# First modulation in plain fp32 on four 32-column strips, tokens loaded first, early projection tiles placed one by one between modulation units

## The chip, the cores and the metric

The kernel runs as one program on all 8 cores of one Trainium2 chip, each core working on its own 64 of the 512 latent tokens in the later stages and repeating the shared stages. The metric is the device time of the slowest core in microseconds (us), as the median of several runs. TensorE (PE) multiplies, VectorE (DVE) and ScalarE (ACT) compute elementwise, GpSimd (POOL) helps them, and SyncE (SP) issues most transfers.

## The reference

One layer of a diffusion backbone. What matters here is its opening:

```
c_act  = silu(c), cc_act = silu(c_ctx)
sh1, sc1, ... = split(c_act @ w_ada + b_ada, 6)        # the same for cc_act
h  = rmsnorm(x)   * norm1_g * (1 + sc1)  + sh1         # 512 latent tokens
hc = rmsnorm(ctx) * norm1_g * (1 + csc1) + csh1        # 256 context tokens
parts = split(h @ w_in), cparts = split(hc @ w_in)
```

All is fp32, the model width is 2048. The first modulation is the part of `c_act @ w_ada` that gives sh1 and sc1: 4096 columns for two vectors. Mixers, output projection, an expert layer with gathered rows and a last norm follow; the change leaves them alone.

## The kernel before, in words

Weights come in units of 1 MB: 128 partitions by four k-tiles of 512 columns. The first modulation has 8 chunks of 512 columns, each of 4 units (32 units, `("mod", n)`). A chunk of even number gives the shifts and the next one the scales of one quarter (four k-tiles) of h, so two chunks complete a quarter. The input projection has heavy blocks `("heavy", s)`, each one unit of `w_in` and four tiles: block s of the first four needs quarter s of h and all 768 tokens. TensorE multiplies at full accuracy by parts: a factor is split into a rounded high part and a remainder, and three products (high by high, low by high, high by low) are summed (`feature_tile`, L154 to L156 for 512 latent tokens, L160 to L162 for 256 context tokens).

`OPENING` is the written-out order of the 36 units. Heavy blocks 0 and 1 stand behind chunks 3 and 5, blocks 2 and 3 behind chunk 7. The same order rules all engines:

- SP loads unit i into stage i mod 4 (L371) once unit i-4 has been read by the splits; tokens are loaded in quarters behind units 3 and 7 (L377, L378).
- ScalarE rounds the unit to its high part (L436), GpSimd (L412, columns from 1408) and VectorE (L581, the columns before) subtract to get the low part. There are three pairs of buffers; the third pair borrows the tiles `h_own_parts` and `light_parts`, so the profile shows products under those names too.
- TensorE multiplies the 4 columns of `c_parts` (high and low parts of both vectors) with high and low parts of the unit: 8 products a unit (L668, L669) into one row group. A finished chunk is copied by ScalarE (L442) and turned into columns by four small products with `pair_sum` (`turn_row`, L635).
- VectorE adds the bias (L559), makes the gain (L563), scales the tokens (L569) and, after ScalarE has shifted and rounded them (L448), makes h's low part (L574).
- The squares of the tokens (L431 on ScalarE, sums on VectorE, L550) end in a plain fp32 product with ones (`sum_squares`, L626 and L627). A plain fp32 product shows as two instructions in the profile.

From block 4 on, ScalarE (L472) and VectorE (L597) split each heavy unit, with light units for the core's own tokens (L480, L418, L689, L690) and the second modulation on VectorE (L609, L612) woven in; ScalarE evicts finished banks (L503) and stores them.

Of the kernel before, what the change touches and what calls it, by code (L numbers as in the profile page):

```python
# [25 lines left out]
F32 = mybir.dt.float32  # L26
# [8 lines left out]
P = 128  # L35
# [42 lines left out]
HEAVY_AFTER = {3: (0,), 5: (1,), MOD1_CHUNKS - 1: (2, 3)}  # L78
OPENING = [unit for c in range(MOD1_CHUNKS)
           for unit in [("mod", 4 * c + u) for u in range(4)] + [("heavy", u) for u in HEAVY_AFTER.get(c, ())]]  # L80
STAGES = 4
assert len(OPENING) % STAGES == 0


def place(s):

    return OPENING.index(("heavy", s)) if s < 4 else len(OPENING) + s - 4


def parts_at(i):  # L90

    return (i + 2) % 3 if i < len(OPENING) else i % 2


assert [parts_at(place(s)) for s in (2, 3)] == [0, 1] and len(OPENING) % 2 == 0


# [194 lines left out]
def modulation_and_input_projection(nc, k, dram):  # L292
# [9 lines left out]
    with ExitStack() as ctx:  # L302
# [5 lines left out]
        stage = k.stage + [take(UNIT) for s in range(2, STAGES)]  # L308
        stage_in = k.stage_in + [sem(f"win_in{s}") for s in range(2, STAGES)]
        own = sb("h_own_parts", [P, KT, 2 * OWN], F32R)  # L310
        light = take(LIGHT_STAGES, LIGHT)
        l_parts = sb("light_parts", [P, 2, LIGHT], F32R)
        l_hi, l_lo = l_parts[:, 0], l_parts[:, 1]

        w_hi, w_lo = (w + [t[:].rearrange("p a n -> p (a n)")] for w, t in ((k.w_hi, own), (k.w_lo, l_parts)))
        acc, bias = take(2, 512), sb("mod2_bias", [1, 2, 512])
        b_ada, g1 = sb("b_ada0", [P, ADA1]), sb("norm1_g", [P, KT])
        csig, craw, parts = sb("c_sig", [P, KT, 2]), sb("c_raw", [P, KT, 2]), sb("c_parts", [P, KT, 4], F32R)
        pair_sum = sb("pair_sum", [4, 2])
# [5 lines left out]
        row = lambda c: out[c % 2][0:4, :]  # L325
# [3 lines left out]
        names = ("small small_too c_sig c_act c_hi c_parts ones sq sqd ss ln rstd mod_lo mod_used row col mod gain g h_hi h_lo "  # L329
# [6 lines left out]
        CUT = 1408  # L336
        MOD1_PLACES = [i for i, (kind, _) in enumerate(OPENING) if kind == "mod"]
        chunk_end = {i: n // 4 for i, (kind, n) in enumerate(OPENING) if kind != "heavy" and n % 4 == 3}
        shift_of = lambda t: t // 4 * 8 + t % 4
        KINDS = ((0, SEQ), (SEQ, TOK))  # L340
        last = END - 1
        STATS = 8
        X_AFTER = {3: (0, 1), 7: (2, 3)}

        LATER = {0: 3}
        gained = {chunk_end_place: c // 2 for chunk_end_place, c in chunk_end.items() if c % 2}

        def wait_read(eng, i):

            kind, n = OPENING[i]  # L350
            eng.wait_ge(kz["lo"], i + 1)
            if kind == "mod":
                eng.wait_ge(z["mod_lo"], n + 1)

        def wait_multiplied(eng, i):

            if i >= 0:
                kind, n = OPENING[i]
                if kind == "mod":
                    eng.wait_ge(z["mod_used"], n + 1)  # L360
                else:
                    plan.wait_used(eng, kz, n)

        @block.sync
        def _(sp):
            sp.dma_start(craw[:], dram["c"]).then_inc(z["small"], 16)
            for i, (kind, n) in enumerate(OPENING):
# [4 lines left out]
                if i == 1:  # L372
                    for dst, name in ((b_ada, "b_ada"), (g1, "norm1_g"), (k.ident, "ident"), (pair_sum, "pair_sum")):
                        sp.dma_start(dst[:], dram[name]).then_inc(z["small_too"], 16)
                for n in X_AFTER.get(i, ()):
                    quarter = slice(n * KT // 4, (n + 1) * KT // 4)
                    sp.dma_start(k.x[:, quarter, 0:SEQ], dram["x"][:, quarter]).then_inc(s_x[n], 16)  # L377
                    sp.dma_start(k.x[:, quarter, SEQ:TOK], dram["ctx"][:, quarter]).then_inc(s_x[n], 16)  # L378
            for s in range(4, slots + 2):
                if s < 6:  # L380
                    wait_read(sp, END - STAGES + s - 4)
                else:
                    sp.wait_ge(kz["lo"], place(s - 2) + 1)
                load_heavy(sp, k, dram, s)
                for a in MOD2_UNITS.get(s, ()):
# [3 lines left out]
                    else:  # L389
                        wait_read(sp, END - 2 + a)  # L390
# [30 lines left out]
        def _(act):  # L421
# [11 lines left out]
            def high(i):  # L433
                act.wait_ge(stage_in[i % STAGES], 16 * (i // STAGES) + 16)
                wait_multiplied(act, i - 3)
                a(w_hi[parts_at(i)][:], stage[i % STAGES][:], ACT.Copy).then_inc(kz["hi"], 1)  # L436

            def copy_row(c):
# [3 lines left out]
                a(row(c), p_row[c % 2][0:4, :], ACT.Copy).then_inc(z["row"], 1)  # L442
# [7 lines left out]
            for i in range(END):  # L450
                high(i)
                for n in X_AFTER.get(i, ()):
                    squares(n)
                if i == STATS:

                    act.wait_ge(z["ones"], 2)
                    act.wait_ge(z["ss"], 1)
# [4 lines left out]
                if i - 1 in chunk_end:  # L462
                    copy_row(chunk_end[i - 1])
# [1534 lines left out]
```

## Time and profile before

| | us |
|---|---|
| median of 3 runs | 1562.18 (1560.62 to 1981.69) |
| profiled execution | 1551.57 |
| its span, slowest core (6) | 1550.0 |
| spans of the eight cores | 1522.2 to 1550.0 |
| busy in the span: PE, DVE, POOL, ACT | 1010.8, 910.5, 554.6, 379.7 |

Times inside the trace are us from the start of the span of core 6. A row of a timeline has the start, the duration, the engine, the line of the kernel, the operation, output <- inputs and the shapes; in square brackets is the idle time before it and what ended it. "x8" joins 8 instructions in one row. The granted clock is a share of 2.4 GHz: 1.00 is 2.4 GHz, 0.50 is 1.2 GHz.

### The profile page before, as it was taken

To read this page: it belongs to the slowest core of one execution; us is meant where nothing else is said; L and a number is where in the kernel's file an instruction comes from. 1 tells how busy PE (TensorE), PEld (TensorE's weight loads), DVE (VectorE), ACT (ScalarE), POOL (GpSimd) and SP (SyncE) were. 2 spreads that over 40 slices of the span, in tenths; PEclk is the share of its full clock that TensorE was granted. 3 is DMA by queue.
4 is the path that set the end of the run, shared out by engine and by line. 5 is a ranking of instruction groups with operands and counts; after the bars stand their busy time and mean duration, and the time that the engine had idled before them with its cause. 6 is when DMAs were issued, how large, how long until landed. Compare 5 with 4: busy or idle time off the path is not lost. (4 is left out here: it accounts for less than half of the span.)

```text
span 1550.0 us, 14781 instructions; the slowest of 8 cores (1522.2 to 1550.0 us)
## 1 busy us (share of the span) xinstructions
PE 1010.8 (65%) x4666; PEld 742.3 (48%) x4666; DVE 910.5 (59%) x1030; ACT 379.7 (24%) x458; POOL 554.6 (36%) x309
## 2 busy tenths in 40 slices
PE   2678899989999999698889998888720000000005
PEld 0244487767778778587678776662310000000000
DVE  4586756265665423564634531832359988677776
ACT  5555532224331325244231211321100000000001
POOL 4535404333333322221110001710136758577650
PEclk8689998988999999898899998989865555555555
DMA  9877667589785754566565664589999999999994
GB/s 295 269 225 221 213 195 225 168 288 301 268 294 203 245 175 146 161 199 186 183 201 170 205 222 128 191 267 338 338 327 342 333 343 341 334 340 341 337 338 156
DMA packets 91446, 389.51 MB, mean 251 GB/s; under 512 B 9480, under 2 KB 28744, under 8 KB 55976
## 3 DMA queue, kind: packets, MB, share of 16 engines
q1 hardware_dynamic: 53864, 211.82, 42.2%
q0 software_dynamic: 18432, 134.23, 25.3%
q10 hardware_dynamic: 19072, 42.51, 8.0%
q8 instruction: 38, 0.62, 0.2%
q14 instruction: 40, 0.33, 0.1%
HBM read 369.61 MB, written 18.92 MB: 251 GB/s over the span
## 5 line engine op out<-in xcount | busy, mean ns | idle before, releaser
L1648 PE MATMUL p_rows<-x_own,twice_identity 64*64 64x512 f32 x8 | 7.8, 1080 | 356.0 <-DVE h L1780 356.0
L418 POOL TENSOR_TENSOR light_parts<-arena,light_parts 128x1024 fp32r<-128x1024 f32 x48 | 124.6, 2595 | 284.9 <-ACT light_parts L480 284.9
L1528 POOL DMA_INDIRECT ring<-in_u,expert x64 | 114.4, 1787 | 169.5 <-PE p_rows L1599 99.7
L1648 PEld LDWEIGHTS p_rows<-x_own,twice_identity 64*64 64x64 f32 x8 | 1.1, 202 | 361.5 <-issue 361.5
L1745 DVE SCALAR_TENSOR_TENSOR mod_scale<-ring,h 128x2048 f32<-128x2048 f32 x64 | 146.7, 2293 | 36.4 <-DMA ring<-in_u,expert 31.4
L154 PE MATMUL p_proj_bank<-h_hi,win_hi 128*128 128x512 f32 x384 | 162.2, 422 | 1.1 <-PEq L302 0.7
L1528 POOL DMA_INDIRECT ring<-in_v,expert x64 | 139.0, 2172 | 58.3 <-DVE mod_gate L1780 23.3
L155 PE MATMUL p_proj_bank<-h_lo,win_hi 128*128 128x512 f32 x384 | 157.6, 410 | 0.0
L156 PE MATMUL p_proj_bank<-h_hi,win_lo 128*128 128x512 f32 x384 | 156.2, 407 | 0.0
L171 PE MATMUL p_proj_bank<-win_hi,h_hi 128*128 128x512 f32 x384 | 154.3, 402 | 0.0
L612 DVE SCALAR_TENSOR_TENSOR arena<-arena,c_act 128x512 f32<-128x512 f32 x135 | 140.7, 1042 | 22.9 <-DMA arena<-in_w_ada 9.5
L172 PE MATMUL p_proj_bank<-win_hi,h_lo 128*128 128x512 f32 x384 | 152.8, 398 | 0.0
L173 PE MATMUL p_proj_bank<-win_lo,h_hi 128*128 128x512 f32 x384 | 152.6, 397 | 0.0
L933 DVE SCALAR_TENSOR_TENSOR mod_acc<-mod_half,c_act,mod_acc 128x512 f32<-128x512 f32 x105 | 84.0, 800 | 60.1 <-DMA mod_half<-in_w_ada 52.3
L597 DVE TENSOR_TENSOR win_lo<-win_stage,win_hi 128x2048 fp32r<-128x2048 f32 x21 | 48.1, 2290 | 98.4 <-ACT win_hi L472 98.4
L1780 DVE SCALAR_TENSOR_TENSOR h<-ring,expert_weight,h 128x2048 f32<-128x2048 f32 x36 | 84.7, 2352 | 22.7 <-DMA ring<-in_v,expert 22.0
L480 ACT ACTIVATE light_parts<-arena 128x1024 fp32r<-128x1024 f32 x48 | 50.9, 1060 | 156.0 <-PE p_mod_row L690 147.9
L154 PEld LDWEIGHTS p_proj_bank<-h_hi,win_hi 128*128 128x128 f32 x384 | 77.4, 201 | 18.0 <-issue 12.0
L156 PEld LDWEIGHTS p_proj_bank<-h_hi,win_lo 128*128 128x128 f32 x384 | 76.7, 200 | 17.7
L171 PEld LDWEIGHTS p_proj_bank<-win_hi,h_hi 128*128 128x128 f32 x384 | 74.4, 194 | 22.1 <-issue 6.9
L918 DVE TENSOR_TENSOR win_lo<-win_stage,win_hi 128x2048 fp32r<-128x2048 f32 x15 | 34.4, 2292 | 82.7 <-ACT win_hi L819 82.7
L173 PEld LDWEIGHTS p_proj_bank<-win_lo,h_hi 128*128 128x128 f32 x384 | 74.3, 193 | 15.8
(274 smaller groups left out, 2068.1 us busy)
## 6 DMA issues: line engine op xcount, KB each, us to landing
arena<-in_w_ada SPq DMA_DIRECT2D x52, 1024.0 KB, 7.6
win_stage<-in_w_in SPq DMA_DIRECT2D x38, 1024.0 KB, 10.4
mod_half<-in_w_ada SPq DMA_DIRECT2D x56, 512.0 KB, 4.7
arena<-in_w_in ACTq DMA_DIRECT2D x48, 512.0 KB, 6.7
win_stage<-in_w_ada SPq DMA_DIRECT2D x16, 1024.0 KB, 7.0
ring<-in_w_out SPq DMA_DIRECT2D x16, 1024.0 KB, 11.8
ring<-in_w_query SPq DMA_DIRECT2D x16, 1024.0 KB, 30.9
x_all<-in_x SPq DMA_DIRECT2D x4, 1024.0 KB, 19.2
```

The source lines that it names most:

```text
L154: mm(dst, hi[:, w], tok(k.h_hi), start=first, stop=False)
L155: mm(dst, hi[:, w], tok(k.h_lo), start=False, stop=False)
L156: last = mm(dst, lo[:, w], tok(k.h_hi), start=False, stop=final)
L171: mm(bank[c][:], k.h_hi[:, kt, tok], hi[:, w], start=kt == 0, stop=False)
L172: mm(bank[c][:], k.h_lo[:, kt, tok], hi[:, w], start=False, stop=False)
L173: last = mm(bank[c][:], k.h_hi[:, kt, tok], lo[:, w], start=False, stop=kt == KT - 1)
L418: nc.gpsimd.tensor_tensor(l_lo, light[:, l % LIGHT_STAGES], l_hi.bitcast(F32), ALU.subtract).then_inc(z["l_lo"], 1)
L612: v.scalar_tensor_tensor(sofar, w, c, sofar, ALU.mult, ALU.add).then_inc(z["acc"], 1)
L933: v.scalar_tensor_tensor(acc[:], w, c, acc[:], ALU.mult, ALU.add).then_inc(z["acc"], 1)
L1528: nc.gpsimd.indirect_dma_start(ring[row_place(n)][:], None, dram[table], bass.IndirectOffsetOnAxis(expert[:, pick:pick + 1], 0)).then_inc( ...
L1745: v.scalar_tensor_tensor(products[:], ring[row_place(pick)][:], 1.0, h2[:], ALU.mult, ALU.mult, accum_out=pre[:, pick:pick + 1]).then_inc( ...
L1780: v.scalar_tensor_tensor(acc[:], row[:], w, acc[:], ALU.mult, ALU.add).then_inc(z["y"], 1)
```

## The change

- The modulation units are no longer split. `c_wide` holds the two vectors in the first two of 32 columns, the rest zero, in plain fp32. The four k-tiles of a unit go to four 32-row groups of one bank (four strips of 32 array columns), so each strip sums four k-tiles of the chunk; `strip_sum` (128 by 2) adds the strips when the row is turned. The whole 128 by 512 bank is copied for that.
- Tokens are loaded ahead of all units, and TensorE starts with the sum of squares.
- There are 6 stages in place of 4; the two new ones lie over `h_own_parts` and `light_parts`. The third pair of parts is gone, and heavy blocks use the two pairs by s mod 2.
- `OPENING` is now 8 modulation units and one heavy unit, four times. On TensorE the tiles of block q (q = 0, 1, 2) follow units 8(q+1)+3 to 8(q+1)+6, one tile each; block 3 is last. Rows are turned behind the first unit of the next chunk.
- ScalarE and VectorE work quarter by quarter: both rows, then h, then the split of block q. GpSimd does nothing in the opening but three fills.

```
-HEAVY_AFTER = {3: (0,), 5: (1,), MOD1_CHUNKS - 1: (2, 3)}
-STAGES = 4
+QUARTER = 8
+OPENING = [unit for q in range(4) for unit in [("mod", QUARTER * q + u) for u in range(QUARTER)] + [("heavy", q)]]
+OPENING_TILES = {QUARTER * (q + 1) + 3 + c: (q, c) for q in range(3) for c in range(4)}
+STAGES = 6
...
+            for n in range(4):
+                quarter = slice(n * KT // 4, (n + 1) * KT // 4)
+                sp.dma_start(k.x[:, quarter, 0:SEQ], dram["x"][:, quarter]).then_inc(s_x[n], 16)
+                sp.dma_start(k.x[:, quarter, SEQ:TOK], dram["ctx"][:, quarter]).then_inc(s_x[n], 16)
             for i, (kind, n) in enumerate(OPENING):
                 if i >= STAGES:
                     wait_read(sp, i - STAGES)
...
-            for i in MOD1_PLACES:
-                b = parts_at(i)
-                pool.wait_ge(kz["hi"], i + 1)
-                wait_multiplied(pool, i - 3)
-                nc.gpsimd.tensor_tensor(w_lo[b][:, CUT:], stage[i % STAGES][:, CUT:], w_hi[b][:, CUT:].bitcast(F32), ALU.subtract).then_inc(z["mod_lo"], 1)
...
+            for n in range(4):
+                squares(n)
...
+            for q in range(4):
+                copy_row(2 * q)
+                copy_row(2 * q + 1)
+                for t in range(4):
+                    shifted(4 * q + t)
+                heavy_hi(q)
...
+            for q in range(4):
+                modulation(2 * q)
+                modulation(2 * q + 1)
+                for work, t in ((scaled, 0), (scaled, 1), (scaled, 2), (low, 0), (scaled, 3), (low, 1), (low, 2), (low, 3)):
+                    work(4 * q + t)
+                heavy_lo(q)
...
+            def opening_tile(q, c):
+                if c == 0:
+                    pe.wait_ge(z["ln"], 2)
+                    pe.wait_ge(z["h_lo"], 8 * q + 8)
+                heavy_tile(q, c)
+
+            def mod_unit(n):
+
+                c, u = n // 4, n % 4
+                i = OPENING.index(("mod", n))
+                if u == 0 and c >= 2:
+                    pe.wait_ge(z["mod"], c - 1)
+                pe.wait_ge(stage_in[i % STAGES], 16 * (i // STAGES) + 16)
+                for t in range(4):
+                    product = mm(p_row[c % 2][32 * t:32 * t + 32, :], c_wide[:, 4 * u + t], stage[i % STAGES][:, t * 512:(t + 1) * 512], start=u == 0, stop=u == 3)
+                product.then_inc(z["mod_used"], 1)
+
+            sum_squares()
+            for n in range(4 * MOD1_CHUNKS):
+                mod_unit(n)
+                if n % 4 == 0 and n:
+                    turn_row(n // 4 - 1)
+                if n in OPENING_TILES:
+                    opening_tile(*OPENING_TILES[n])
+            turn_row(MOD1_CHUNKS - 1)
+            for c in range(4):
+                opening_tile(3, c)
```

## Rows read from the trace of the kernel before

**Rows 1.** view of all cores; the slowest of the eight

```profile
core 6: 1550.0 us, clock 0.800
```

**Rows 2.** table of time stretches, core 6: start:end, busy us (count) by engine, clock, DMA

```profile
20.00:40.00 20.00, 5.96 (x21) 1.87 (x22) 12.73 (x11) 12.76 (x13) 8.62 (x4) 0.75 0.99 330
...
60.00:80.00 20.00, 15.14 (x45) 5.22 (x44) 11.98 (x9) 12.42 (x11) 14.14 (x5) 0.64 0.64 213
```

**Rows 3.** view of waits, first 220 us: who waited <- for whom: us, times, longest

```profile
PE p_mod_row L668 <- POOL win_lo L412: 33.2, 13, 12.1
...
PE p_mod_row L668 <- POOL light_parts L412: 21.0, 8, 13.1
```

**Rows 4.** groups by line and shape, first 205 us: busy us, mean ns | idle before

```profile
L412 POOL TENSOR_TENSOR win_lo<-win_stage,win_hi 128x640 fp32r<-128x640 f32 x10 | 29.7, 2973 | 45.2 <-ACT win_hi L436 45.2
...
L436 ACT ACTIVATE win_hi<-win_stage 128x2048 fp32r<-128x2048 f32 x12 | 22.8, 1905 | 6.3 <-PE p_proj_bank L162 2.8 <-DMA win_stage<-in_w_in 1.9 <-DMA win_stage<-in_w_ada 1.4
...
L581 DVE TENSOR_TENSOR win_lo<-win_stage,win_hi 128x1408 fp32r<-128x1408 f32 x10 | 19.4, 1938 | 11.8 <-ACT win_hi L436 11.7
```

**Rows 5.** timeline of TensorE: start us, duration us, operation; starts of modulation units

```profile
70.49 0.59 PE L668 MATMUL p_mod_row<-h_own_parts,c_parts 128*4 128x512 f32 x1 [2.71 <-POOL light_parts L412]
...
73.87 0.63 PE L668 MATMUL p_mod_row<-win_hi,c_parts 128*4 128x512 f32 x1
...
160.24 0.39 PE L668 MATMUL p_mod_row<-win_hi,c_parts 128*4 128x512 f32 x1
...
162.08 0.40 PE L668 MATMUL p_mod_row<-h_own_parts,c_parts 128*4 128x512 f32 x1
```

**Rows 6.** timeline of TensorE: plain fp32 products, on two strips and on whole array

```profile
1114.37 0.38 PE L1642 MATMUL p_turned<-arena 128*128 128x256 f32 x1
...
1114.67 7.09 PE L1599 MATMUL p_rows<-ring,mix 128*64 128x512 f32 x32
...
1040.57 3.54 PE L1599 MATMUL p_rows<-ring,mix 128*64 128x512 f32 x8 [2.21 <-PEq L1046]
...
59.61 1.91 PE L627 MATMUL p_proj_bank<-arena,ones 128*128 128x512 f32 x2
```

**Rows 7.** timelines of TensorE and ScalarE: heavy block 3, first product and after its end

```profile
202.53 0.40 PE L154 MATMUL p_proj_bank<-h_hi,win_hi 128*128 128x512 f32 x1
...
220.00 0.60 ACT L503 ACTIVATE proj_out<-p_proj_bank 128x512 f32<-128x512 f32 x1 [4.01 <-PE p_proj_bank L162]
```

**Rows 8.** timelines of TensorE, VectorE, ScalarE: from last turned row to the split

```profile
188.85 1.05 PE L635 MATMUL p_mod_row<-pair_sum,proj_out 4*128 4x2 f32 x8
...
190.00 0.17 DVE L559 TENSOR_TENSOR mod<-p_mod_row,b_ada 128x8 f32<-128x8 f32 x1 [0.64 <-PE p_mod_row L635]
...
195.92 3.25 DVE L574 SCALAR_TENSOR_TENSOR h_lo<-x_all,mod,h_hi 128x512 fp32r<-128x512 f32 x6
...
187.07 2.29 DVE L581 TENSOR_TENSOR win_lo<-arena,win_hi 128x2048 fp32r<-128x2048 f32 x1 [2.73 <-ACT win_hi L436]
...
196.10 1.13 ACT L448 ACTIVATE h_hi<-x_all,mod 128x512 fp32r<-128x512 f32 x2 [0.99 <-DVE x_all L569]
```

**Rows 9.** DMA view of the first 60 us; ScalarE's timeline at the last tokens

```profile
DMA packets 6418, 18.20 MB, mean 303 GB/s; under 512 B 753, under 2 KB 2929, under 8 KB 4977
...
53.31 1.58 ACT L431 ACTIVATE arena<-x_all 128x768 f32<-128x768 f32 x2 [2.20 <-DMA x_all<-in_ctx]
```

**Rows 10.** timeline of TensorE: the sum of squares

```profile
58.62 1.19 PE L626 MATMUL p_proj_bank<-arena,ones 128*128 128x256 f32 x2 [7.83 <-DVE arena L550]
```

**Rows 11.** timelines of TensorE and ScalarE: a stall in heavy block 4 and its end

```profile
227.92 0.60 ACT L503 ACTIVATE proj_out<-p_proj_bank 128x512 f32<-128x512 f32 x1 [7.33 <-DMA kept_proj_f_maj<-proj_out]
...
235.84 0.77 PE L689 MATMUL p_mod_row<-light_parts,h_own_parts 128*128 128x512 f32 x1 [6.45 <-POOL light_parts L418]
...
241.53 0.48 PE L154 MATMUL p_proj_bank<-h_hi,win_hi 128*128 128x512 f32 x1
```

**Rows 12.** table of time stretches, core 6: one later stretch

```profile
450.00:500.00 50.00, 50.00 (x213) 40.34 (x213) 26.01 (x21) 12.34 (x11) 17.63 (x7) 0.96 0.57 201
```

More of the change, by code:

```diff
@@ L324, in modulation_and_input_projection @@
         sums = acc[:].rearrange("p a n -> p (a n)")[:, 0:TOK]
-        row = lambda c: out[c % 2][0:4, :]
+        row = lambda c: out[c % 2]
         p_row = [pb(f"p_mod_row{s}") for s in range(2)]
@@ L328, in modulation_and_input_projection @@
         ss_lat, ss_ctx = bank[0], bank[1]
-        names = ("small small_too c_sig c_act c_hi c_parts ones sq sqd ss ln rstd mod_lo mod_used row col mod gain g h_hi h_lo "
+        names = ("small small_too c_sig c_act c_wide ones sq sqd ss ln rstd mod_used row col mod gain g h_hi h_lo "
                  "own l_hi l_lo l_used acc mod_sum")
@@ L634, in turn_row, with heavy_tile @@
                 for t in range(4):
-                    out = mm(p_row[c % 2][:, 2 * t:2 * t + 2], row(c)[:, t * P:(t + 1) * P], pair_sum[:], start=True, stop=True)
+                    out = mm(p_row[c % 2][:, 2 * t:2 * t + 2], row(c)[:, t * P:(t + 1) * P], strip_sum[:], start=True, stop=True)
                 out.then_inc(z["col"], 1)
-            def heavy(s, between):
+            def heavy_tile(s, c):
                 n, u = s // 4, s % 4
                 part, tiles = HEAVY[n][0], plan.tiles[n]
-                hi, lo = w_hi[parts_at(place(s))], w_lo[parts_at(place(s))]
-                pe.wait_ge(kz["lo"], place(s) + 1)
-                for c in range(len(tiles)):
-                    if u == 0:
-                        plan.wait_free(pe, kz, n, c)
-                        if part == "f_maj":
-                            plan.wait_free(pe, kz, n, 4 + c // 2)
-                    product = token_tile(nc, k, hi, lo, bank, u, c) if part == "i" else feature_tile(nc, k, hi, lo, bank, u, c, part)
-                    if u == 3:
-                        product.then_inc(kz["done"], 1)
-                    elif c == len(tiles) - 1:
-                        product.then_inc(kz["used"], 1)
-                    between(c)
@@ L656, in _ @@
-            for i, (kind, n) in enumerate(OPENING):
-                before = chunk_end.get(i - 1)
-                if kind != "heavy":
-                    c, u = n // 4, n % 4
-                    if u == 0 and c >= 2:
-                        pe.wait_ge(z["mod"], c - 1)
-                    sums_of = p_row[c % 2]
-                    wait_read(pe, i)
-                    hi, lo = w_hi[parts_at(i)], w_lo[parts_at(i)]
-                    for t in range(4):
-                        kt, cols = 4 * u + t, slice(t * 512, (t + 1) * 512)
-                        mm(sums_of[0:4, :], parts[:, kt], hi[:, cols], start=kt == 0, stop=False)
-                        product = mm(sums_of[0:4, :], parts[:, kt], lo[:, cols], start=False, stop=kt == KT - 1)
-                    product.then_inc(z["mod_used"], 1)
-                    if before is not None:
-                        turn_row(before)
-                    if i == STATS - 1:
-                        sum_squares()
-                else:
-                    pe.wait_ge(z["ln"], 2)
-                    pe.wait_ge(z["h_lo"], 8 * n + 8)
-                    heavy(n, lambda c: turn_row(before) if c == 0 and before is not None else None)
+                hi, lo = w_hi[s % 2], w_lo[s % 2]
@@ new lines, in heavy_tile @@
+                if c == 0:
+                    pe.wait_ge(kz["lo"], s + 1)
+                if u == 0:
+                    plan.wait_free(pe, kz, n, c)
+                    if part == "f_maj":
+                        plan.wait_free(pe, kz, n, 4 + c // 2)
+                product = token_tile(nc, k, hi, lo, bank, u, c) if part == "i" else feature_tile(nc, k, hi, lo, bank, u, c, part)
+                if u == 3:
+                    product.then_inc(kz["done"], 1)
+                elif c == len(tiles) - 1:
+                    product.then_inc(kz["used"], 1)
@@ L693, in _ @@
             for s in range(4, slots):
-                def between(c):
-                    tiles = len(plan.tiles[s // 4])
+                tiles = len(plan.tiles[s // 4])
+                for c in range(tiles):
+                    heavy_tile(s, c)
                     for l in lights_at(s, c, tiles):
```

141 lines of the change are left out of this document (51 added, 90 removed).

## The prediction

> **What bounds the kernel now.** I began with the view of all cores: the time is that of core 6, and its trace is used throughout [rows 1]. Its profiled execution took 1551.57 us, 1550.0 of it span; the median of the runs shown is 1562.18, 10.6 us more. The sum below is a difference on the profiled execution and is then added to that median.
>
> The change touches the opening only, up to the end of heavy block 3. That block starts at 202.53; the eviction that waits 4.01 us for its last tile starts at 220.00, so I put its end at 219.9 [rows 7]. What comes after is a TensorE stream with no idle time in the stretch shown [rows 12], in the same order before and after, so I let the opening's difference pass through to the end one for one.
>
> In the opening the table of stretches says two things [rows 2]. From 20 to 40 us the transfers are the limit (DMA share 0.99, TensorE busy 6 of 20 us). From 60 to 80 us they are not (0.64), TensorE is busy 15 of 20, at a granted clock of 0.64. The view of waits names the cause: the modulation products wait for GpSimd's share of the split, 33.2 + 21.0 us over 21 waits [rows 3]. The groups show the price of splitting one unit: ScalarE 1.9 us, VectorE 1.94, GpSimd 2.97 [rows 4]. With so long a GpSimd step, and only three pairs of parts, a unit goes through in about 3 us while TensorE needs 1.84 for it at the full clock of 2.4 GHz and 3.38 at the half, 1.2 GHz [rows 5].
>
> What the order before does well must be seen too: blocks 0 and 1 stand a chunk or more behind the modulation that they need, and block 2 stands behind the last chunk. So the scaling and rounding of each quarter of h runs while TensorE has another block to do. The last quarter's chain (190.00 to 199.17) lies wholly under block 2 [rows 7, 8].
>
> **The change, part by part.**
>
> *Splits of 32 modulation units go.* ScalarE gives back 32 x 1.9 = 61 us, VectorE 32 x 1.94 = 62, GpSimd 32 x 2.97 = 95 [rows 4]. None of this is on TensorE; its worth is at most the 54 us of waits [rows 3], and something takes their place: see the chain.
>
> *The products.* Eight rounded products of 4 columns become four plain fp32 products, each of two instructions, on four strips of 32 columns. No row shows 32-column strips. The nearest is the output projection, plain fp32 on two strips of 64: 32 instructions in 7.09 us, 0.222 us each, and 8 in 3.54 us at half clock [rows 6]. On the whole array such an instruction takes 0.85 us at half clock (two end 1.91 us after the first starts, each 1.06 long), so 0.43 at full [rows 6]. Bounds for a unit: 0.85 us if four strips run together, 3.4 if none do. I take 8 x 0.222 = 1.77 us, 3.54 at half clock. The reason is order: the second instruction of a product needs the strip of the first, and products start in program order, so at any time the second half of one strip runs beside the first half of the next. That holds for two strips and for four. TensorE's work for modulation hardly changes (1.77 against 1.84).
>
> *Switches between strips and the whole array.* 10 a quarter lie between units, turned rows and tiles. A 256-column plain fp32 product on the whole array should free the array after 0.21 us; the strip product behind it starts after 0.30 [rows 6]. So 0.09 each, 0.9 us a quarter. The Trainium skill (TensorEngine Tiling (Array Packing), Key Properties) says that changing the tiling mode drains the engine; that speaks against spreading tiles one by one, and the trace agrees at 0.09 us a change.
>
> *Tokens first.* TensorE now begins with the sum of squares. Tokens are 6.29 MB; at 303 GB/s [rows 9] they land by 21 us; before, the sum came 5.3 us after the last tokens (53.31 to 58.62) [rows 9, 10]. So it comes at 26 to 30 us. The SP queue issues eight token transfers before the first unit, so units start late, but the units up to number 8 are limited by transfers either way: tokens, units 0 to 8 and heavy block 0 are 16.8 MB. At the mean of the first 60 us that is 55.4 us; by the last tokens before (14.7 MB landed at 53.3 [rows 9]) it is 61. I take 58. Four small loads now stand behind eight tokens and two units; they are needed at the first turned row, near 40 us, and cost nothing.
>
> *Loads past a heavy block.* Six stages; unit 13's load waits on SP for the split of block 0 and holds all behind it, the same in each quarter. It is wanted two tiles and a unit (10 us) after that split, and transfers take about 6 to 8 us from issue. Nothing is charged; if cover is gone, some 2 us a quarter.
>
> *The chain, now bare.* Block q needs h of quarter q, and in the new order of ScalarE and VectorE its split stands behind that. From the end of the last turned row (188.85 + 1.05 = 189.90) to the last low part (195.92 + 3.25 = 199.17) are 9.3 us; the split adds 2.29, wakes 0.2: 11.8 us [rows 8]. ScalarE's own rounding of the block (1.9 us) starts when its last shift ends at 197.23 and is done at 199.1, hidden [rows 4, 8]. Under the chain TensorE has just three units, 17 to 19 and their like, 5.3 us; after unit 31 it has none.
>
> *The clock.* After an idle 6.45 us TensorE ran at half clock from 235.84 to 241.53, losing 2.85 us [rows 11]. The new wait is 6.5 us a quarter, so I charge 2.85 after each of the four.
>
> **The sum.** Unit 8 landed at 58; unit at half clock 3.5, turned row at half clock 1.9: 63.4. Chain 11.8: block 0 starts at 75.2 (99.5 before). A quarter: four tiles 17.4 (block 3 before, 219.9 less 202.53), five units outside the chain 8.9, two turned rows 2.1, switches 0.9, chain 11.8, clock 2.85: 43.9. Block 1 at 119.1, block 2 at 163.0. The last: tiles 17.4, four units 7.1, rows 2.1, switches 0.9, clock 2.85, chain 11.8: 42.1, block 3 at 205.1. It ends 17.4 + 2.85 later: 225.3. Against 219.9 that is +5.4 us; the profiled execution would be 1557.0, the median **1568 us**. What is gained by an early block 0 is given back quarter by quarter, at a pace no better than before. What comes late next is the split of each heavy block.
>
> **The rivals.**
>
> *A, the forecast* (chance 0.52): as above. Its own range: landing 3 us either way, switches up to 3 us more, late loads up to 6, half the clock charges gone (-6): 1559 to 1580.
>
> *B, four strips together* (0.15): a unit takes 0.85 us. Of the units, 5 + 5 + 4 lie outside chains: 14 x 0.92 = 13 us, and unit 8 at half clock 1.8: 1553. For it stands that two strips do overlap; against it, that the overlap seen is one of two instructions. The Trainium skill (TensorE: Matmul & The Clock Gate, Part 3) has a packed group last as one product plus 4 ns for each further tile, which is this case; no row here shows four.
>
> *C, strips that gain nothing* (0.10), the slower side: 32-column strips run one behind the other, a unit takes 3.4 us. Then 14 x 1.63 = 23 us, unit 8 at half clock 3.3: +26 on the forecast, 1594, just past the 2% line. It decides from 3.4 us a unit. Against it: the two strips of [rows 6].
>
> *D, no clock charge* (0.10): the three units in the wait keep the clock up: -11.4, 1556. The clock of 0.64 [rows 2] beside such gaps speaks against it.
>
> *E, a later stall goes* (0.08): the 6.45 us wait in block 4 came of a store that ScalarE waited 7.33 us for [rows 11]; other transfer times may free it: 1561.
>
> The remaining 0.05 is for what I haven't seen.
>
> **The numbers.** Under 2%, about 31 us, a measurement of this kernel can't be told from no change: 1531 to 1593. Faster needs a gain twice that of B: 0.02. Slower needs C with a little more, or an unseen cost: 0.07. Same: 0.91. The range 1547 to 1584 holds A, B, D and E with a few us about them, and leaves C out.
>
> **What would show it.** Sum of squares at 26 to 30 us; block 0's first product near 75; turned rows for chunks 3, 5 and 7 with about 44 us between them; 6 to 7 us of TensorE idle before each block, put down to the VectorE split, and 11 to 12 before block 3; units at 1.8 us; block 3 ending near 225. A unit at 0.9 or 3.4 us, or blocks that start without a wait, make the prediction wrong; so does an end of the span that doesn't move with block 3's.

## The result: 1.2% faster, below the range of the prediction

| | before | after |
|---|---|---|
| median, us | 1561.4 (4 runs, 1553.87 to 1981.69) | 1541.42 (4 runs, 1536.03 to 1542.22) |
| ratio | | 0.9883, 95% interval 0.9847 to 0.992 |
| profiled execution, us | 1551.57 | 1542.22 |
| its span, slowest core | 1550.0, core 6 | 1540.7, core 6 |
| block 4's first product (end of the opening), us | 219.73 | 208.09 |

The time of 1981.69 us is of an execution in a slow state, which the ratio leaves out; without it the median before is 1560.62. I forecast 1568 us, 5 more than before, and a range of 1547 to 1584. The kernel came out at 1541, 20 us faster by the medians (12 to 24 by the interval of the ratio), 9 by the two profiled executions. "Within 2%" was right, the sign was not.

The view of all cores again has core 6 as the slowest [rows 1].

```profile
core 6: 1540.7 us, clock 0.787
```

TensorE's timeline at the first product of each heavy block shows where the time was made up. The columns are as in [rows 7]: start, duration, engine, line, operation, and in brackets the idle time before it.

```profile
74.87 0.76 PE L141 MATMUL p_proj_bank<-h_hi,win_hi 128*128 128x512 f32 x1 [4.01 <-DVE win_lo L548]
...
112.93 0.77 PE L141 MATMUL p_proj_bank<-h_hi,win_hi 128*128 128x512 f32 x1 [8.29 <-DVE win_lo L548]
...
150.85 0.76 PE L141 MATMUL p_proj_bank<-h_hi,win_hi 128*128 128x512 f32 x1 [6.79 <-DVE win_lo L548]
...
188.58 0.77 PE L141 MATMUL p_proj_bank<-h_hi,win_hi 128*128 128x512 f32 x1 [11.75 <-DVE win_lo L548]
...
208.09 0.44 PE L141 MATMUL p_proj_bank<-h_hi,win_hi 128*128 128x512 f32 x1
```

Block 0 starts at 74.87, forecast 75.2. Then the paths part: the blocks stand 38.06, 37.92 and 37.73 us apart and the last lasts 19.51, where I had 43.9, 43.9, 42.1 and 20.25. The view of waits of the opening has the waits for the split that I expected, and beside them waits for transfers (total, times, longest, in us).

```profile
PE p_proj_bank L588 <- DVE arena L516: 32.6, 1, 32.6
PE p_proj_bank L141 <- DVE win_lo L548: 30.8, 4, 11.7
PE p_mod_row L631 <- DMA arena<-in_w_ada: 6.9, 3, 4.9
...
PE p_mod_row L631 <- DMA win_stage<-in_w_ada: 4.5, 3, 1.8
...
PE p_mod_row L631 <- DMA opening_stage<-in_w_ada: 3.3, 2, 2.6
```

The 54 us of waits for GpSimd [rows 3] are gone; 30.8 us for the split of the block and 14.7 us for transfers (12.4 of them before block 0 starts) stand in their place. The timeline of one modulation unit explains the pace. The first view is cut after 0.1 us, so it lists the instructions that started in it; the second shows the whole unit, the rest two units back to back behind a tile.

```profile
81.19 0.64 PE L631 MATMUL p_mod_row<-win_stage,c_wide 128*32 128x512 f32 x4
```

```profile
81.19 1.07 PE L631 MATMUL p_mod_row<-win_stage,c_wide 128*32 128x512 f32 x8
...
97.91 0.28 PE L148 MATMUL p_proj_bank<-h_lo,win_hi 128*128 128x256 f32 x1
98.03 0.28 PE L149 MATMUL p_proj_bank<-h_hi,win_lo 128*128 128x256 f32 x1
98.24 1.07 PE L631 MATMUL p_mod_row<-opening_stage,c_wide 128*32 128x512 f32 x8
99.12 1.04 PE L631 MATMUL p_mod_row<-win_stage,c_wide 128*32 128x512 f32 x8
100.22 1.02 PE L597 MATMUL p_mod_row<-strip_sum,proj_out 128*128 128x2 f32 x8
```

Four instructions start within 0.1 us of each other, and all eight are over 1.07 us after the first start. The trace doesn't name the strips, but one strip does one instruction at a time (see the run on one strip), so the four are on four. The next unit starts 0.88 us behind the last one, where I had put 1.77. All four strips run together. By the Trainium skill (TensorE: Matmul & The Clock Gate, Part 3), a packed group lasts as long as one product plus some 4 ns for each further tile. The trace agrees: one product of two instructions of 0.43 us and three further tiles give 0.87 us, as an estimate by that page, against the measured 0.88.

The chain behind a quarter is as forecast. The last turned row ends at 100.22 + 1.02 = 101.24, block 1 starts at 112.93: 11.7 us, forecast 11.8. VectorE's part of it:

```profile
101.36 0.17 DVE L525 TENSOR_TENSOR mod<-p_mod_row,b_ada 128x8 f32<-128x8 f32 x1 [17.85 <-PE p_mod_row L597]
...
107.29 3.26 DVE L540 SCALAR_TENSOR_TENSOR h_lo<-x_all,mod,h_hi 128x512 fp32r<-128x512 f32 x6
...
110.50 2.29 DVE L548 TENSOR_TENSOR win_lo<-opening_stage,win_hi 128x2048 fp32r<-128x2048 f32 x1
```

The split (L548) stands behind the low part of h (L540), as in the forecast. The table of stretches shows both sides of the order: from 80 to 100 us TensorE is wholly busy at full clock while VectorE and ScalarE do next to nothing; from 100 to 120 they work through the chain and TensorE is busy 11 of 20 us (columns as in [rows 2]).

```profile
80.00:100.00 20.00, 20.00 (x128) 13.88 (x126) 0.17 (x1) 0.52 (x1) 0.00 (x0) 1.00 0.99 320
100.00:120.00 20.00, 11.17 (x68) 6.88 (x64) 11.13 (x19) 6.72 (x11) 0.00 (x0) 0.74 0.50 175
```

### The profile page after: what moved, and what is told of

Same layout as the page of the kernel before. It is cut to its first block and busy times, and to the rows that moved or that the text cites. A ratio compares the mean times of both kernels' runs of the same rounds, so it can differ in the third digit from the quotient of the medians.

```text
span 1540.7 us, 14433 instructions; the slowest of 8 cores (1513.1 to 1540.7 us)
## 1 busy us (share of the span) xinstructions
PE 994.2 (65%) x4666; PEld 743.0 (48%) x4666; DVE 836.0 (54%) x997; ACT 320.6 (21%) x426; POOL 473.3 (31%) x278
## 5 line engine op out<-in xcount | busy, mean ns | idle before, releaser
L141 PE MATMUL p_proj_bank<-h_hi,win_hi 128*128 128x512 f32 x384 | 165.9, 432 | 31.6 <-DVE win_lo L548 30.8
L142 PE MATMUL p_proj_bank<-h_lo,win_hi 128*128 128x512 f32 x384 | 160.9, 419 | 0.0
L1492 POOL DMA_INDIRECT ring<-in_v,expert x64 | 143.9, 2249 | 53.0 <-DVE mod_gate L1744 19.5
L143 PE MATMUL p_proj_bank<-h_hi,win_lo 128*128 128x512 f32 x384 | 159.8, 416 | 0.0
L158 PE MATMUL p_proj_bank<-win_hi,h_hi 128*128 128x512 f32 x384 | 157.5, 410 | 0.0
L159 PE MATMUL p_proj_bank<-win_hi,h_lo 128*128 128x512 f32 x384 | 156.0, 406 | 0.0
L160 PE MATMUL p_proj_bank<-win_lo,h_hi 128*128 128x512 f32 x384 | 156.0, 406 | 0.0
L548 DVE TENSOR_TENSOR win_lo<-win_stage,win_hi 128x2048 fp32r<-128x2048 f32 x21 | 48.1, 2288 | 107.1 <-ACT win_hi L423 107.1
L159 PEld LDWEIGHTS p_proj_bank<-win_hi,h_lo 128*128 128x128 f32 x384 | 76.6, 200 | 15.5
## 6 DMA issues: line engine op xcount, KB each, us to landing
win_stage<-in_w_ada SPq DMA_DIRECT2D x12, 1024.0 KB, 14.7
```

What stands on the lines that cost most here:

```text
L141: mm(dst, hi[:, w], tok(k.h_hi), start=first, stop=False)
L142: mm(dst, hi[:, w], tok(k.h_lo), start=False, stop=False)
L143: last = mm(dst, lo[:, w], tok(k.h_hi), start=False, stop=final)
L158: mm(bank[c][:], k.h_hi[:, kt, tok], hi[:, w], start=kt == 0, stop=False)
L159: mm(bank[c][:], k.h_lo[:, kt, tok], hi[:, w], start=False, stop=False)
L160: last = mm(bank[c][:], k.h_hi[:, kt, tok], lo[:, w], start=False, stop=kt == KT - 1)
```

## The experiments

Ten kernels, each the changed one with one edit, on three chips. Those of one chip share their runs of the kernel before: chip A (the first four) 1545.41 us, chip B (loads later, balanced, grouped, filled) 1545.96, chip C (the last two) 1568.81. Between chips only the ratios to before and the times of the opening, read as block 4's first product, are compared. Both vary by a few us from core to core and run to run: the unedited change has 208.09 in one profile and 210.13 in another.

### The change again

No edit. It is the base for the others, and asks whether what the opening gains comes out at the end.

> The changed kernel once more, unaltered, to have its time, its opening and the kernel before on one chip. The opening of the changed kernel ends (block 4's first product) 11.6 us earlier than before's (208.1 against 219.7), the profiled executions differ by 9.3 us, the medians by 20. Theory P (what the opening gains passes through and nothing else does): 11 to 13 us faster, ratio 0.992. Theory R (something after the opening gains as well): 18 us faster or more, ratio 0.988 or less.

Measured: 1531.68 us, ratio 0.9915 (0.9887 to 0.9943), so 13.7 us below before. The opening ended here:

```profile
210.13 0.40 PE L141 MATMUL p_proj_bank<-h_hi,win_hi 128*128 128x512 f32 x1
```

An opening shorter by 10 to 12 us and a kernel shorter by 9 to 20 fit a difference that goes through to the end. The kernels below bear this out. Against the change again, openings and times (by the ratios) differ by 11.3 and 11.6 us on two strips, 33.3 and 35.4 on one, -7.8 and -11.1 with blocks under the chain, -38.3 and -37.3 balanced.

### Two strips, and one

The forecast hung on one number, the unit's price, and on an argument from order. Two strips in place of four, then one:

```
-    product = mm(p_row[c % 2][32 * t:32 * t + 32, :], ..., start=u == 0, stop=u == 3)
+    j = t % 2                       # one strip: t % 1
+    product = mm(p_row[c % 2][32 * j:32 * j + 32, :], ..., start=u == 0 and t < 2, stop=u == 3 and t >= 2)
```

Only the rows that are used are copied and turned.

> The changed kernel with the four k-tiles of a unit on two strips of 32 columns in place of four. Theory S (strips run together, each taking its own two instructions; the mis-sized term is the unit's price): a unit takes 1.75 us at full clock in place of 0.98; 14 units lie outside the chains, so the opening ends 11 us later (near 219) and the kernel is 11 us slower than the changed one, equal to the kernel before within 3 us. Rival O (the forecast's order rule, two halves at a time whatever the number of strips): no change against four strips. Rival W (units hide under loads): under 4 us.

> The changed kernel with all four k-tiles on one strip. Theory S: a unit takes 3.4 us at full clock, 2.4 more than on four strips; 14 units outside chains give 34 us, and the first eight units, 3.4 us each at full clock and 6.8 at half against a landing every 3.3 us, another 4 to 20: 38 to 55 us slower than the changed kernel, about 30 to 40 slower than before. If the clock stays high because TensorE never rests, the lower end.

Measured on two strips: 1544.6 us, ratio 0.999 (0.9967 to 1.0012). TensorE's timeline, two units back to back and the end of the opening:

```profile
102.27 1.91 PE L632 MATMUL p_mod_row<-opening_stage,c_wide 128*32 128x512 f32 x8
104.01 1.89 PE L632 MATMUL p_mod_row<-win_stage,c_wide 128*32 128x512 f32 x8
...
221.42 0.40 PE L141 MATMUL p_proj_bank<-h_hi,win_hi 128*128 128x512 f32 x1
```

On one strip: 1569.91 us, ratio 1.0144 (1.01 to 1.0188).

```profile
110.30 3.62 PE L632 MATMUL p_mod_row<-opening_stage,c_wide 128*32 128x512 f32 x8
113.76 3.60 PE L632 MATMUL p_mod_row<-win_stage,c_wide 128*32 128x512 f32 x8
...
243.45 0.40 PE L141 MATMUL p_proj_bank<-h_hi,win_hi 128*128 128x512 f32 x1
```

A unit of eight instructions takes 3.46 us on one strip, 1.74 on two, 0.88 on four: 0.43 us for each instruction of one strip, divided by the strips. The price that I had forecast for four strips is that of two. With it the kernel would have been no faster than before (0.999), and the opening 11 us longer than it is. This settles the sign of my error: at two strips the opening ends at 221.42, against 219.73 in the profile of before.

### Blocks under the chain

Does TensorE's wait for the chain cost what the rows say? Blocks 0 and 1 are put whole behind units 16 and 24, blocks 2 and 3 behind the last turned row, so that each chain has other work beside it. The order of loads and splits stays.

```
-OPENING_TILES = {QUARTER * (q + 1) + 3 + c: (q, c) for q in range(3) for c in range(4)}
+OPENING_TILES = {QUARTER * (q + 2): [(q, c) for c in range(4)] for q in range(2)}
+OPENING_TILES[4 * QUARTER] = [(q, c) for q in (2, 3) for c in range(4)]
```

> The changed kernel with each block moved behind the next quarter's eight units and its turned row: blocks 0 and 1 stand behind units 16 and 24, blocks 2 and 3 behind unit 31. So the scaling and rounding of quarter q+1 runs while TensorE has block q. Theory C (the bare chain of 11.8 us a quarter and the clock after it set the pace of 37.9 us): waits before blocks 1 to 3 vanish; transfers become the limit of the opening (tokens and 36 units, 44 MB, at 303 to 330 GB/s: the last unit at 135 to 147 us), then a turned row and two blocks of 17.3: the opening ends at 173 to 185 in place of 208, 23 to 35 us sooner, and the kernel is as much faster than the changed one, near 1510 to 1518. Rival T (TensorE's work sets the pace, the waits are filled by other work that only moves): under 5 us. Rival L (loads stand behind held stages while a whole block runs): the opening ends at 190 or later.

Measured: 1520.93 us, ratio 0.9843 (0.9817 to 0.9868), 10.8 us below the change. The opening ends at 202.32, later than the 173 to 185 that I expected with the waits gone. SP's timeline of load issues shows why, and TensorE's what it costs.

```profile
52.26 3.11 SPq L349 DMA_DIRECT2D win_stage<-in_w_ada  x2
74.51 0.80 SPq L349 DMA_DIRECT2D arena<-in_w_ada  x2
...
124.14 1.21 SPq L349 DMA_DIRECT2D win_stage<-in_w_ada  x2
147.72 0.80 SPq L349 DMA_DIRECT2D arena<-in_w_ada  x2
```

```profile
80.72 1.93 PE L632 MATMUL p_mod_row<-arena,c_wide 128*32 128x512 f32 x8 [6.53 <-DMA arena<-in_w_ada]
...
132.29 1.94 PE L632 MATMUL p_mod_row<-arena,c_wide 128*32 128x512 f32 x8 [7.42 <-DMA arena<-in_w_ada]
...
202.32 0.40 PE L142 MATMUL p_proj_bank<-h_hi,win_hi 128*128 128x512 f32 x1
```

SP issues no load from 55.4 to 74.5 us, and TensorE waits 6.53 us for the first one behind the gap (80.72). The heavy unit of block q is loaded right behind its quarter and holds its stage until the split, which stands behind the chain; there are six stages, so the load six units later waits for it, and all loads behind that one. The second gap, from 125.4 to 147.7, lies under block 1 and no wait of TensorE follows it. The wait at 132.29 has another cause: the six stages hold units that stand behind the whole of block 0 on TensorE and are read from 117 us on only, so the load for it was issued at about 120. From 75 us on, TensorE waits 22.6 us for transfers here, 2.3 in the changed kernel. The same first gap is in the changed kernel (52.16 to 74.80), where TensorE's own wait mostly covers it:

```profile
52.16 2.86 SPq L348 DMA_DIRECT2D win_stage<-in_w_ada  x2
74.80 0.80 SPq L348 DMA_DIRECT2D arena<-in_w_ada  x2
```

### Loads later, and both together

"Loads later" is the first of two kernels: each heavy unit comes two modulation units later in the common order, so its stage is held shorter. Then "balanced": the same loads, with the tiles of block 0 behind units 14 to 17, of block 1 behind 22 to 25, one of block 2 behind unit 28 and seven tiles at the end.

```
+for n in range(4 * QUARTER):
+    OPENING.append(("mod", n))
+    if n >= QUARTER and n % QUARTER == 1:
+        OPENING.append(("heavy", n // QUARTER - 1))
+OPENING.append(("heavy", 3))
+# balanced only:
+for q, first in ((0, 14), (1, 22)):
+    for c in range(4):
+        OPENING_TILES[first + c].append((q, c))
+OPENING_TILES[28].append((2, 0))
+OPENING_TILES[4 * QUARTER] = [(2, c) for c in range(1, 4)] + [(3, c) for c in range(4)]
```

> The changed kernel with the loads of heavy blocks 0, 1 and 2 moved two units later in the load order (behind units 9, 17, 25 in place of 7, 15, 23), all else as it is. Theory L (a heavy unit holds its stage until its split, and SP stands behind it: in the changed kernel no load is issued from 55 to 74.8 us): the loads run through, units 13 and later come sooner. As TensorE waits there for the chain and not for loads, the worth is what units 8 to 11 and unit 8's landing gain: unit 8 lands one load (3.3 us) sooner in each quarter where it is late, which is the first only: 3 to 7 us faster than the changed kernel. Rival N (loads lie under TensorE's work in every quarter): within 2 us of it.

> Loads as in the run with later loads, and tiles so that each chain has other work over it: block 0's tiles behind units 14 to 17, block 1's behind 22 to 25, one of block 2's behind 28 and three behind unit 31, then block 3. Theory C+L (bare chains and held stages are what is left): the last unit lands near 140 to 150 and the opening ends 17.3 + 12.9 + 2 later plus the clock, at 175 to 185, where the kernel with blocks under chains ended at 202 and the changed one at 210: 25 to 35 us faster than the changed kernel if all passes through, near 1500. Rival D (work after the opening was covered by it: light units, stores of block 3, loads of the second modulation): the opening ends there but the kernel gains 10 us less than the opening.

Loads later: 1529.84 us, ratio 0.9891 (0.9872 to 0.991), opening 203.39. The opening is 5 to 7 us shorter than in the two profiles of the change, and the ratio is 4 us below that of the change again (0.9915), but the intervals overlap. By itself the edit is worth some 4 us, which these runs can't tell from nothing. The gap in SP's issues has shrunk from 22.6 us (52.16 to 74.80) to 13.3:

```profile
58.60 4.00 SPq L353 DMA_DIRECT2D arena<-in_w_ada  x2
71.90 1.03 SPq L353 DMA_DIRECT2D opening_stage<-in_w_ada  x2
```

Balanced: 1496.16 us, ratio 0.9674 (0.9656 to 0.9692), 50 us below before. The opening ends here:

```profile
171.84 0.40 PE L151 MATMUL p_proj_bank<-h_hi,win_hi 128*128 128x512 f32 x1
```

That is 38 us less than in the change again; by the ratios (0.9674 against 0.9915) the kernel is 37 us shorter. Here too an opening's gain comes out whole. The waits of its modulation products, and four stretches:

```profile
PE p_mod_row L641 <- DMA opening_stage<-in_w_ada: 7.0, 4, 3.5
PE p_mod_row L641 <- DMA win_stage<-in_w_ada: 4.9, 4, 1.5
PE p_mod_row L641 <- DMA arena<-in_w_ada: 4.4, 4, 1.5
```

```profile
60.00:80.00 20.00, 13.54 (x59) 3.38 (x58) 11.29 (x20) 6.76 (x10) 0.00 (x0) 0.50 1.00 347
80.00:100.00 20.00, 20.00 (x121) 15.09 (x121) 7.84 (x17) 5.87 (x10) 0.00 (x0) 1.00 0.99 339
...
120.00:140.00 20.00, 19.06 (x131) 12.30 (x129) 10.63 (x18) 6.77 (x10) 0.00 (x0) 1.00 0.99 341
140.00:160.00 20.00, 19.09 (x116) 16.31 (x109) 13.80 (x21) 10.59 (x13) 0.00 (x0) 1.00 0.61 202
```

No wait for the split (L548 in the changed kernel) is left, and from 60 to 80 us the share of the DMA engines is 1.00, where the change has 0.59. Up to 80 us the bound is the transfers: every wait above starts before. From there on it is TensorE itself, busy at least 19 of every 20 us at full clock. The wait for the chain and the held stage seem to have covered for each other: moving the tiles alone gave 10.8 us, moving the loads alone some 4, both together 37. But the tiles don't stand as in the run before: balanced places the tiles of blocks 0 and 1 one by one, two units earlier, so that no whole block holds the stages, and brings one tile of block 2 forward. What these are worth apart wasn't measured.

### Grouped tiles

The four tiles of each block stand together behind unit 8(q+1)+3, in place of one by one.

```
+OPENING_TILES = {QUARTER * (q + 1) + 3: [(q, c) for c in range(4)] for q in range(3)}
```

> The changed kernel with the four tiles of blocks 0, 1 and 2 together behind units 11, 19 and 27, not spread one by one. If a change between strips and the whole array drains the engine at the 0.09 us of the forecast, 6 fewer changes a quarter give 0.5 us each: within 2 us, faster if anything. If spreading is what lets loads run on (a unit read between tiles frees a stage), up to 8 us slower.

Measured: 1528.15 us, ratio 0.9894 (0.9871 to 0.9916), opening 206.04. The ratio is 3 us below that of the change again (0.9915), less than the intervals; the opening is 2 to 4 us shorter. So spreading the tiles gives nothing. It brings changes between strips and whole array: 8 a quarter, 2 here, so 18 fewer in all. In the changed kernel's trace the change to strips costs 0.09 us: the 256-column product at 98.03 is followed after 0.21 us, where its like are 0.12 apart (97.91 to 98.03). The change back costs 0.22: the tile behind the unit at 125.31 starts after 1.00 us, not 0.88, and its first k-tile takes 1.15 us, not 1.05. That is 0.31 for the pair, so 18 changes are 2.8 us by the trace, as much as the ratio moved, though the intervals don't show it. The Trainium skill (TensorEngine Tiling (Array Packing), Key Properties) says that changing the tiling mode drains the engine; the trace agrees with a small price, but the kind of product (plain or rounded) changes at the same place, and no run parts the two.

### Waits filled

In place of idle time TensorE does unneeded plain fp32 products over the chain, 7 before each of blocks 0 to 2 and 9 before block 3, into a row's bank between its turning and its next use. It asks what the idle time costs beyond itself.

```
+def fill(c, count):
+    pe.wait_ge(z["mod"], c + 1)
+    for _ in range(count):
+        mm(p_row[c % 2][:], k.ones[:], c_wide[:].rearrange("p a n -> p (a n)"), start=True, stop=True)
```

> The changed kernel with plain fp32 products of no use put into the bare waits on TensorE (7 behind units 11, 19 and 27, 9 behind the last turned row, 0.85 us each at full clock), so that the engine does not rest. The first four k-tiles of block 1 took 4.95 us where three spacings at full clock are 3.15. Theory G (half clock after the wait costs 1.8 us a block): blocks 1 to 3 start at once at full clock, the opening ends 5 us sooner and the kernel is 3 to 6 us faster. Rival F (the products end late or the clock falls anyway): 0 to 8 us slower.

Measured: 1528.5 us, ratio 0.9889 (0.9865 to 0.9913), opening 205.71. The fills and what is left of the waits:

```profile
106.29 6.28 PE L637 MATMUL p_mod_row<-c_wide,ones 128*128 128x512 f32 x14
```

```profile
PE p_proj_bank L141 <- DVE win_lo L548: 2.6, 2, 1.7
```

Block 3 takes 16.87 us behind a fill (188.84 to 205.71), 18.48 behind the idle wait in the change again. So the half clock behind an idle wait of some 12 us costs 1.6 us there, not 2.85. In the kernel's time (4 us below the change again by the ratios) the four charges, 6.4 us, can't be told from the intervals.

### The old order with the new unit

Blocks 0 and 1 and their loads behind units 15 and 23, 2 and 3 behind 31, as before the change; the modulation stays on four strips. ScalarE also waits for one more splitting step before it borrows the buffers of its own tokens.

```
+    OPENING += [("heavy", q) for q in {15: (0,), 23: (1,), 31: (2, 3)}.get(n, ())]
+OPENING_TILES = {15: [(0, c) for c in range(4)], 23: [(1, c) for c in range(4)]}
+OPENING_TILES[4 * QUARTER] = [(q, c) for q in (2, 3) for c in range(4)]
```

> The changed kernel with the order of before: blocks 0 and 1 and their loads behind units 15 and 23, blocks 2 and 3 behind unit 31, all rows turned behind the next chunk's first unit. Units stay whole in plain fp32 on four strips, tokens first. Theory U (the gain of the change is the cheap unit without splits, the new order gives none of its own): chains lie under blocks as before, block 0 starts late as before, and stages are held by blocks that wait for h; the opening ends at 200 to 212, where the changed order gives 210 and before 219.7, so the kernel lies within 8 us of the changed one. Rival V (the new order is worth something by itself): the opening ends past 215, equal to before.

Measured: 1551.2 us, ratio 0.9887 (0.98 to 0.9975), opening 207.0. The ratio is that of the change; the interval is wide. So the cheap, unsplit unit gives the gain without the new order, which adds none that these runs show. The run is not the whole old order: ScalarE keeps the order of the changed kernel, and that has a cost here, in the view of waits and the timelines:

```profile
PE p_mod_row L602 <- ACT proj_out L409: 37.0, 4, 12.5
```

```profile
123.44 1.84 PE L602 MATMUL p_mod_row<-strip_sum,proj_out 128*128 128x2 f32 x8 [11.56 <-ACT proj_out L409]
```

```profile
79.88 1.91 ACT L427 ACTIVATE win_hi<-opening_stage 128x2048 fp32r<-128x2048 f32 x1 [13.26 <-DMA opening_stage<-in_w_in]
```

On ScalarE the copy of the next finished row stands behind the rounding of the heavy block (L427). The block's load now stands eight units later, so ScalarE waits for it (13.26 us for block 0), and TensorE, 2.5 us later, for the copy. What the old order would give with ScalarE in step with the loads, as it was before the change, wasn't run; it may well be more.

### Tokens later

Tokens are loaded behind units 1 and 3, and the sum of squares stands behind unit 3.

```
+                for n in {1: (0, 1), 3: (2, 3)}.get(i, ()):
+                    quarter = slice(n * KT // 4, (n + 1) * KT // 4)
+                    sp.dma_start(k.x[:, quarter, 0:SEQ], dram["x"][:, quarter]).then_inc(s_x[n], 16)
```

> The changed kernel with the token loads behind units 1 and 3 and the sum of squares behind unit 3. Theory B (unit 8's landing, not the tokens, starts the first chain; the same 16.8 MB lie before it): block 0 starts at 74 to 78 us as before this edit, within 3 us of the changed kernel. Rival K (tokens first is worth the time that squares and rows take from ScalarE): row 0 can be turned only behind the squares, block 0 starts 4 to 10 us later and the kernel is as much slower.

Measured: 1542.17 us, ratio 0.9849 (0.9776 to 0.9922), block 0 at 74.71, opening 206.74. Block 0 doesn't move (74.87 in the change), and the time doesn't rise. Tokens first is worth nothing in this place that these runs show.

## Why the prediction was wrong

**The step that failed is the unit's price**, in "The products": 1.77 us in place of 0.88. The bounds there, 0.85 and 3.4, held, and they were both of the right mechanism: 3.46 on one strip, 1.74 on two. What failed was the choice between them. I took the price of two strips for four, because the second instruction of a product must follow the first on its strip and products start in program order, so that only two strips would ever be busy. The four starts within 0.1 us at 81.19 show that the second instruction of one product doesn't keep the first of the next three from starting. The row I leaned on, 0.222 us an instruction on two strips [rows 6], fits "the second half of one product beside the first half of the next" and "all strips together" alike, since on two strips both give the same pace. The starts would have told them apart. By my argument the first instruction of that row begins alone and the second only when it ends, 0.43 us on. Cut after a few hundredths of a us, the trace of before has two started by then, and no third until 1115.1:

```profile
1114.67 0.65 PE L1599 MATMUL p_rows<-ring,mix 128*64 128x512 f32 x2
```

So the argument from order was refuted by the row that it was to explain. Rival B had the mechanism and the price, and I gave it 0.15. The row nearest to the case was nearest in kind, but not in the number of strips, on which the price hangs.

Its size: 14 units lie outside the chains, 14 x (1.77 - 0.88) = 12.5 us of the 17.2 by which the opening ended early (208.09 against 225.3). B gave 1553, and so is not the whole.

**The clock charge was mis-sized.** Half clock after each wait was right, and so was its place; 2.85 us was not. The first three k-tiles of block 1 last from 112.93 to 117.88, 4.95 us, and at full clock a k-tile takes 1.05, three of them 3.15:

```profile
117.88 0.40 PE L141 MATMUL p_proj_bank<-h_hi,win_hi 128*128 128x512 f32 x1
```

That is 1.8 us, and the filled kernel gave 1.6. The same reading gives 2.0, 1.6 and 1.5 us at blocks 0, 2 and 3: 7.0 in all where I had 11.4, 4.4 less. Behind the wait of [rows 11] TensorE was busy without a gap from 235.84 to 241.53, at a granted clock of 0.50; why full clock came back after 5.7 us there and after 3 to 4 here isn't shown.

**Small terms.** Four tiles at full clock take 16.8 us (16 k-tiles of 1.05), not 17.4, which I had read off block 3 of before: it took 17.2, with the granted clock at 0.94 from 208 to 220, and I had put its end 0.2 late. That makes 2.4 us over four blocks. The switches are 1.2 a quarter, not 0.9, which takes 1 us back. This is by the rest of the quarter from 112.93 to 150.85: 37.9 us, less tiles 16.8, five units 4.4, turned rows 1.9, chain 11.8 and clock 1.8. One term that I didn't have cost 1.2: from about 198 us on the k-tiles of block 3 are 1.19 us apart in place of 1.05 (206.90 to 208.09), at a granted clock of 0.81. So block 3 took 19.51: 16.8, 1.5 of half clock, 1.2 of this.

```profile
206.90 0.44 PE L141 MATMUL p_proj_bank<-h_hi,win_hi 128*128 128x512 f32 x1
```

| term | forecast, us | measured, us | moves the end by, us |
|---|---|---|---|
| 14 units outside the chains | 1.77 each | 0.88 each | -12.5 |
| half clock, four blocks | 11.4 | 7.0 | -4.4 |
| tiles, four blocks | 17.4 each | 16.8 each | -2.4 |
| turned rows, block 0's start | 2.1 a quarter, 75.2 | 1.9 a quarter, 74.87 | -0.9 |
| switches | 0.9 a quarter | 1.2 a quarter | +1.0 |
| lower clock in block 3 | none | 1.2 | +1.2 |
| sum | | | -18.0 |

The end moved by -17.2, so the terms account for it to about 1 us.

**What held, and what held by luck.** Block 0 at 74.87 for 75.2 is luck in part:

```profile
59.46 1.93 PE L631 MATMUL p_mod_row<-arena,c_wide 128*32 128x512 f32 x8 [4.86 <-DMA arena<-in_w_ada]
```

Unit 8 landed at 59.46, 1.5 us later than I took it, and at half clock took 1.9 us, 1.6 less than the 3.5 of the wrong price; the two errors cancel. The chain held, 11.7 to 11.8 for 11.8, and so did the wait before block 3, 11.75 for 11 to 12. The waits before the others were 4.01, 8.29 and 6.79 for 6 to 7: only the last is in, as cheap units under the chain leave more of it bare. Splits are gone, and waits for the block's split are in their place. The late loads, charged at nothing, cost 2.3 us in all from block 0 on. The stall of rival E stayed, at 5.91 us in place of 6.45. The end that moves with block 3's: 10 to 12 us in the opening and 9 to 20 at the end, with 38 and 37 in the balanced kernel. "A pace no better than before" is true at 1.77 us a unit, as the two-strip run shows, and false at 0.88.

**The sum of squares** came late:

```profile
32.61 1.19 PE L588 MATMUL p_proj_bank<-arena,ones 128*128 128x256 f32 x2 [32.61 <-DVE arena L516]
```

I had 26 to 30: I let it follow the tokens' landing, but VectorE works on the 16 k-tiles from 13.1 to 32.5 us, 1.04 us for each and about 1 us of idle time behind every four. It had no effect, as the kernel with tokens later shows.

**What stays open.** How much of the 20 us between the medians is the opening's: its 11.6 us and the second chip's 13.7 say that the first medians are on the high side, but no run names another source. What later loads are worth by themselves, some 4 us or nothing. And what the old order gives with ScalarE in step.

## What to carry to other kernels

Read the two-strip price of a product as "so much a strip, all strips at once" before reading it as a floor: when a row can't tell two mechanisms apart, forecast both with near equal chances, above all when the sign hangs on it. And look at the starts first: a timeline cut a few hundredths of a us behind the first start shows how many instructions began together. When a wait is replaced by another, look at what the order would be if both engines had work for it: here the change itself left TensorE idle for 30 us and SP silent for 20 at a time, and moving tiles and loads together gave 37 us on top of the change's 13.7 on the same scale. A wait and a held buffer behind it should be mended together, as either alone shows much less.

## What the runs showed of the hardware

- A plain fp32 product of 512 columns, on 128 rows and 32-column strips, is two instructions of 0.43 us at 2.4 GHz. Four of them take 3.46 us on one strip, 1.74 on two and 0.88 on four, written in the order first product, second product and so on. The instructions start four, two or one at a time.
- Going from the whole array to 32-column strips and back costs about 0.31 us (0.09 and 0.22), the change between rounded and plain products included. With nine such pairs fewer the ratio was 3 us lower, which lies inside the intervals.
- An idle time of 7 to 12 us before a block cost 1.5 to 1.8 us at half clock behind it here; 6.45 us cost 2.85 in [rows 11].
- From 198 us on all eight cores of the changed kernel's profiled execution had k-tiles of 1.19 us in place of 1.05, at a granted clock of 0.81 to 0.82 from 198 to 208; in the profile of the change again it was 1.00 in this stretch.
- At a DMA share of 0.99 to 1.00 the balanced kernel moves 339 to 347 GB/s in the stretches shown; before, it was 330 at a share of 0.99 and 213 at 0.64 [rows 2].
